# Moving row units, key transposes and a few products of ones in an eight-core hybrid SSD, attention and PEER block

## The chip, the cores and the metric

One Trainium2 chip, all 8 cores. Every core computes 64 of the 512 tokens and there is no exchange between cores: core c gets a window of 512 tokens that ends with its own 64, padded in front. The metric is device microseconds of the slowest core. All data are float32; the large products that must be exact are made as three passes over a high and a low part.

## The reference

One layer with two sub-layers, D = 1024, 512 tokens:

```
mod = silu(c) @ w_ada + b_ada                    # six vectors: shift, scale, gate, twice
h   = rms_norm(x, g_norm1) * (1 + sc1) + sh1
proj = h @ w_in     # z, x/B/C, dt | q, k, v, indexer q/k/w | gates s, a
ssd  = chunked SSD over silu(causal_dwconv(x/B/C)), gated with silu(z), normed
attn = softmax attention over the 128 keys that the indexer picks (QK norm, partial rotary)
merged = sigmoid(gate_s) * (ssd @ w_ssd_br) + sigmoid(gate_a) * (attn @ w_attn_br)
x = x + gt1 * (merged @ w_out)
h = rms_norm(x, g_norm2) * (1 + sc2) + sh2
x = x + gt2 * peer(h)     # 8 heads, product keys, top 16 of 128 x 128 experts: gathers of u, v
```

## The kernel before, in words

Five engines run programs written out by hand and joined by semaphores; each engine and each queue is in order. The work goes in these steps: the norm of x and the first two modulation vectors (units ada0), K and V for the window (kv), the indexer's q (qi) and small columns, then 20 tiles of the convolution's channels (b: 4 tiles of B, xs: 16 tiles of x), the own products for 64 tokens (q, c, z0, z1, gs, ga), attention heads, state products, and last the output projections, PEER's queries and the gathers.

**The ring.** Weights come in units of 512 KB through a ring of 8 places (L367, `load`). SP issues the loads in the order that `unit_names` writes out, and for unit i waits until unit i - 8 has been used: by TensorE (own products), by POOL's low part (tiles), by POOL's addition (rows). So one unit that is used late holds back everything behind it. The kv units have buffers of their own (`load_kv`), and L396 to L398 load three constants ahead of z0,0, when `tp_out` is 5.

**Tiles.** For tile m ACT makes the high part (`high_part`, L529, 128x1024), POOL the low part (`low_part`, L450), TensorE 24 matmuls (`tile`, L1464), ACT the first tap (L596) and DVE three further taps (L975), ACT the silu (L606). `first_tap(n)` ends with the high part of tile n + 2.

**Rows.** The 32 row units hold the parts of w_ada for the last four modulation vectors (gt1, sh2, sc2, gt2), eight units each. ACT multiplies a unit in place by its column of cT (`scaled_row`, L658; the first of every eight is done by POOL at L469 instead), POOL adds it to a sum (L473), and TensorE sums over the partitions with ones (`mod_row`, L1338). `ROWS_IN` says how many rows stand in each of the 16 stages of the main loop (`for t in range(NY)`), `ROW_TILES` after which stages TensorE makes the row product. Stage t has tile 4 + t (xs), two units of an own product (L1353) and the rows; in stages 6 to 13 there is an attention head too, and in stages 5, 9 and 13 the state of one group. On ACT the rows come at the end of a stage, behind its silu; in stages 6, 10 and 14 a square root follows (L686), and stages 7 to 13 begin with an exponential (L704).

**Around the tiles 0 to 3.** TensorE does tile 0, then the key transposes (`prep_t(0)` to `prep_t(2)`, L1477 and L1473) that wait for `k_ready`, the eight units of Q (`pair`, L1353), tile 1, C (L1501, waits for `tp_out` 2), the query transposes (`prep_t(3)`, `prep_t(4)`, wait for `q_ready`), the transposes of C, tile 2, the indexer's products, tile 3. ACT copies the transposes (`tp_evac`, L614) and Q (L621). DVE makes norm and rotation of the keys (`head_norm`, `rope`), dt and the decays (among them `rr`, L966), convolution 0, norm and rotation of the queries, convolution 1.

**The start.** ACT squares x in eight parts (L512), DVE adds them (L857), TensorE sums over the partitions (L1331) after `sq_pair`; the first modulation columns are L1375, and the broadcast of the root is one product of `ones` with `rms` (L1419, 128x512).

Of the kernel before, what the change touches and what calls it, by code (L numbers as in the profile page):

```python
# [19 lines left out]
OWN = T // CORES  # L20
# [4 lines left out]
SSD_H, SSD_P, SSD_G, SSD_N = 32, 64, 4, 128  # L25
D_SSD = SSD_H * SSD_P
NY = D_SSD // P
# [4 lines left out]
HH = AH // 2  # L32
# [23 lines left out]

OWN_PRODUCTS = ("z0", "z1", "gs", "ga")

ROW_TILES = (3, 8, 12)

ROWS_IN = (2, 2, 2, 1, 1, 3, 2, 3, 2, 3, 3, 3, 3, 0, 0, 0)
ROWS_TO = [2 + sum(ROWS_IN[:t]) for t in range(NY + 1)]

APART = SLOTS - 8
WHOLE = APART - 8
# [21 lines left out]
def unit_names():  # L87

    u = []
    for k in range(NK // 2):  # L90
        u += [("ada0", 4 * k + i) for i in range(4)] + [("kv", k)]
    rows = iter([("row", j) for j in range(4 * NK)])
    tiles = iter([("b", j) for j in range(4)] + [(f"xs{b}", j) for b in range(SSD_G) for j in range(4)])
    u += [("qi", j) for j in range(4)] + [next(tiles)] + [("q", j) for j in range(4)] + [next(tiles)] + [("q", j) for j in range(4, 8)]
    u += [("c", 0), ("c", 1), next(tiles), ("c", 2), ("c", 3), next(tiles), next(tiles), next(rows), next(tiles), next(rows)]
    for t in range(NY):
        own = OWN_PRODUCTS[t // 4]
        u += list(islice(tiles, 1)) + [(own, 2 * (t % 4)), (own, 2 * (t % 4) + 1)] + list(islice(rows, ROWS_IN[t]))
    u += [("br_a", j) for j in range(8)] + [("br_s", j) for j in range(16)]
    u += [("out", 4 * n + j) for n, j in OUT_UNITS] + [("pq", j) for j in range(8)]  # L100
    return u
# [44 lines left out]
def build(nc, A):  # L146
    F, R, U32, I32 = mybir.dt.float32, mybir.dt.float32r, mybir.dt.uint32, mybir.dt.int32
    ALU, ACT, AX = mybir.AluOpType, mybir.ActivationFunctionType, mybir.AxisListType
# [20 lines left out]
    ident, ones, tri, after = const("ident", [P, P]), const("ones", [P, P]), const("tri", [P, P]), const("after", [P, P])  # L169
# [19 lines left out]
    dt, ad, w_small = const("dt", [P, NT, SSD_H]), const("ad", [P, NT, SSD_H]), const("w_small", [P, NK, NSMALL])  # L189
# [8 lines left out]
    rms = at("rms", [P, T], 149)  # L198
# [74 lines left out]
    with ctx:  # L273
# [150 lines left out]
        def _(pool):  # L424
            step = Steps(pool, pool_step)
            for t, v in ((eps, EPS), (ident, 0.0), (ones, 1.0), (tri, 1.0), (after, 1.0), (fold, 0.0)):
                step(pool.memset(t[:], v))
            step(pool.iota(iota16[:], [[1, PK]], base=0, channel_multiplier=0, allow_small_or_imprecise_dtypes=True))
            step.wait()

# [74 lines left out]
        def _(act):  # L505
# [12 lines left out]
            def high_part(u):  # L518

                m = SPLIT[u]  # L520
                wait_unit(act, u)

                if m >= 2:
                    act.wait_ge(tile_done, m - 1)
                elif m:
                    act.wait_ge(kv_done, NK // 2 - 1 + NT)
                else:
                    act.wait_ge(kv_done, NK // 2 - 1)
                act.activation(whi[:, m % 2], unit(u), ACT.Copy).then_inc(w_hi, 1)  # L529
# [35 lines left out]
            for t in range(NT):  # L565
                act.wait_ge(kv_done, NK // 2 + t)
                act.activation(kk[:, t, 0:KVH].rearrange("p h d -> p (h d)"), bank[t][:, 0:256], ACT.Copy).then_inc(kv_out, 1)
                act.activation(vt[:, t], bank[t][:, 256:512], ACT.Copy).then_inc(kv_out, 1)
            high_part(tile_unit[1])
            act.wait_ge(rope_arg, 2)  # L570
            act.activation(cosT[:], cosT[:], ACT.Sin).then_inc(rope_done, 1)
            act.activation(sinT[:], sinT[:], ACT.Sin).then_inc(rope_done, 1)
# [6 lines left out]
            act.wait_ge(qi_done, 1)  # L579
            act.activation(qq[:, HH:].rearrange("p h d -> p (h d)"), bank[5][:, 0:256], ACT.Copy).then_inc(qi_out, 1)  # L580
            act.activation(wi[:], bank[5][:, 256:260], ACT.Copy, scale=float(IH ** -0.5)).then_inc(qi_out, 1)


            act.wait_ge(sp_dve, 1)
# [5 lines left out]
            def first_tap(n):  # L590

                m = NY + n if n < 4 else n - 4
                act.wait_ge(tile_done, n + 1)
                if n >= 2:
                    act.wait_ge(silu_done, n - 1)
                act.activation(cacc[:, n % 2], bank[n % 2][:], ACT.Identity, scale=convw[:, m, 3:4],  # L596
                               bias=convb[:, m:m + 1]).then_inc(tile_first, 1)
                if 0 < n < len(tile_unit) - 2:
                    high_part(tile_unit[n + 2])
# [14 lines left out]
                act.activation(tp_dst[n], bank[TP_BANK[n]][:, 0:w], ACT.Copy).then_inc(tp_out, 1)  # L614

            first_tap(0)
            high_part(tile_unit[2])
            for n in range(3):
                tp_evac(n)
            act.wait_ge(q_done, 1)  # L620
            act.activation(qq[:, 0:HH].rearrange("p h d -> p (h d)"), bank[6][:], ACT.Copy).then_inc(q_out, 1)  # L621
            act.wait_ge(mean_done, 2)
            act.activation(sm[:, 48:56], sm[:, 16:24], ACT.Sqrt).then_inc(root_done, 1)
            first_tap(1)
            act.wait_ge(c_done, 1)
            act.activation(ctok[:], bank[3][:], ACT.Copy).then_inc(c_first, 1)
# [27 lines left out]
            def scaled_row(j):  # L654

                if j % NK:
                    wait_unit(act, ("row", j))
                    act.activation(unit(("row", j)), unit(("row", j)), ACT.Copy, scale=cT[:, j % NK:j % NK + 1]).then_inc(row_scaled, 1)  # L658

            scaled_row(1)  # L660

            act.wait_ge(ixs_done, 1)
            for g in range(SSD_G):
# [139 lines left out]
        def _(dve):  # L803
# [117 lines left out]
            def rope(blocks):  # L921
# [8 lines left out]
                for x3, t, r0 in blocks:  # L930
# [32 lines left out]
            do(dve.tensor_copy(adz[0:64, NT - 1], ad[0:64, NT - 1]))  # L963
            dve.sem_inc(ad_done, 1)

            dve.tensor_tensor(rr[64:128], tri[64:128, 64:128].unsqueeze(1).to_broadcast([64, SSD_H, OWN]),  # L966
                              ad[64:128, 3].unsqueeze(2).to_broadcast([64, SSD_H, OWN]), ALU.mult).then_inc(ad_done, 1)


            def conv(n):  # L970

                m = NY + n if n < 4 else n - 4
                dve.wait_ge(tile_first, n + 1)
                for k in range(1, CONV_K):
                    ins = dve.scalar_tensor_tensor(cacc[:, n % 2, k:], bank[n % 2][:, 0:T - k], convw[:, m, 3 - k:4 - k],  # L975
                                                   cacc[:, n % 2, k:], ALU.mult, ALU.add)
                    if k < CONV_K - 1:
                        do(ins)
                    else:
                        ins.then_inc(conv_done, 1)  # L980
# [72 lines left out]
            dve.wait_ge(qi_out, 2)  # L1053
            rope([(qq[:], NT, (KVH + 1) * NT)])
            dve.sem_inc(q_ready, 1)
            conv(1)

            for f in range(SSD_G):
# [267 lines left out]
        @block.tensor  # L1326
        def _(pe):
            pe.wait_ge(consts_made, 1)
            pe.wait_ge(sq_pair, 1)
            for t in range(NT):  # L1330
                ins = pe.matmul(bank[7][:, t:t + 1], xsq[:, 0, t * P:(t + 1) * P], ones[:, 0:1], start=True, stop=True)  # L1331
# [13 lines left out]
            def pair(name, j, units, lhs, b, width=CW):  # L1345

                wait_unit(pe, (name, j))
                n = UW // (2 * width)
                w = unit((name, j)).rearrange("p (k h c) -> p k h c", k=n, h=2)
                for a in range(n):  # L1350
                    k = n * (j % units) + a
                    for h in range(2):
                        ins = pe.matmul(lo_hi(b, h)[:, 0:width], lhs(k), w[:, a, h], start=(k == 0), stop=(k == n * units - 1))  # L1353
                free(name, j, ins)
# [130 lines left out]
            pe.wait_ge(kv_out, 2 * NT)  # L1485
            tile(0)
            pe.wait_ge(small_out, 2)
            pe.wait_ge(k_ready, 1)
            for n in range(3):
                prep_t(n)  # L1490
            for j in range(8):
                pair("q", j, 8, own, bank[6])
            tile(1)

            pe.wait_ge(tp_out, 2)
# [397 lines left out]
```

## Time and profile before

| | us |
|---|---|
| runs of the kernel before, three | 577.48, 578.2, 565.02 (median 577.48) |
| profiled execution, its own time | 565.31 |
| its span on the slowest core (core 7) | 563.6 |
| spans of the eight cores | 551.6 to 563.6 |
| busy on core 7: TensorE, DVE, ACT, POOL | 406.2, 317.1, 217.3, 226.5 |

The span runs from the first to the last instruction of a core; the time of the execution is 1.7 us more than the longest span. Busy time is an average over steps with different limits, so the rows below are cut by stretch, by wait and by instruction.

### The profile page before, as it was taken

To read this page: it belongs to the slowest core of one execution; us is meant where nothing else is said; L and a number is where in the kernel's file an instruction comes from. 1 tells how busy PE (TensorE), PEld (TensorE's weight loads), DVE (VectorE), ACT (ScalarE), POOL (GpSimd) and SP (SyncE) were. 2 spreads that over 40 slices of the span, in tenths; PEclk is the share of its full clock that TensorE was granted. 3 is DMA by queue.
4 is the path that set the end of the run, shared out by engine and by line. 5 is a ranking of instruction groups with operands and counts; after the bars stand their busy time and mean duration, and the time that the engine had idled before them with its cause. 6 is when DMAs were issued, how large, how long until landed. Compare 5 with 4: busy or idle time off the path is not lost.

```text
span 563.6 us, 6382 instructions; the slowest of 8 cores (551.6 to 563.6 us)
## 1 busy us (share of the span) xinstructions
PE 406.2 (72%) x2220; PEld 230.0 (41%) x2220; DVE 317.1 (56%) x780; ACT 217.3 (39%) x377; POOL 226.5 (40%) x141
## 2 busy tenths in 40 slices
PE   0779998999979999999999999233445542334057
PEld 0437874567636566566574556111111110011012
DVE  2566565789877563464353235964495378447430
ACT  3345353584724697779724213220121012001010
POOL 1000111152965578568700000545634453348651
PEclk9998999999989999999999999768667676977569
DMA  7999629783598958759887996899999999999994
GB/s 200 332 326 332 183 83 297 219 295 144 161 324 261 305 199 315 232 190 293 261 287 247 332 321 237 258 338 336 337 343 335 336 331 341 336 331 319 335 338 174
DMA packets 35312, 157.29 MB, mean 279 GB/s; under 512 B 4048, under 2 KB 4176, under 8 KB 27984
## 3 DMA queue, kind: packets, MB, share of 16 engines
q1 hardware_dynamic: 24912, 89.76, 49.3%
q0 software_dynamic: 10368, 67.11, 35.3%
q8 instruction: 18, 0.29, 0.2%
q14 instruction: 14, 0.11, 0.1%
HBM read 156.60 MB, written 0.26 MB: 278 GB/s over the span
## 4 chain that ended last, share of the span: by engine, by line
PE 42%; DMA 32%; DVE 9%; issue 6%; ACT 5%; POOL 5%; SPq 0%; DVEq 0%; POOLq 0%; ACTq 0%
DMA row<-UV,idx 24%; PE bank L1464 12%; PE bank L1353 7%; PE bank L1793 4%; PE bank L1408 3%; DMA ring<-units 3%; POOL row L494 3%; PE bank L1562 3%; DMA kvw<-kv 3%; DMA xT<-xT 2%; POOL ada L473 2%; PE bank L1687 1%; PE bank L1447 1%; PE bank L1550 1%; ACT ring L658 1%
## 5 line engine op out<-in xcount | busy, mean ns | idle before, releaser
L1793 PE MATMUL bank<-row,place 128*64 128x512 f32 x256 | 83.3, 813 | 119.1 <-ACT place L790 119.1
L494 POOL DMA_INDIRECT row<-UV,idx x56 | 79.3, 1416 | 145.7 <-DVE idx L1257 71.2
L1297 DVE CUSTOM_DVE_ANT_0 row<-row,h 128x1024 f32<-128x1024 f32 x64 | 77.5, 1224 | 72.2 <-DMA row<-UV,idx 71.9
L450 POOL TENSOR_TENSOR wlo<-ring,whi 128x1024 fp32r<-128x1024 f32 x20 | 47.4, 2370 | 132.2 <-ACT whi L529 132.2
L1793 PEld LDWEIGHTS bank<-row,place 128*64 128x64 f32 x256 | 23.0, 187 | 178.8 <-ACT place L790 139.6
L473 POOL TENSOR_TENSOR ada<-ada,ring 128x1024 f32<-128x1024 f32 x28 | 67.8, 2422 | 23.8 <-ACT ring L658 21.3
L975 DVE SCALAR_TENSOR_TENSOR cacc<-bank,pack,cacc 128x511 f32<-128x511 f32 (+2 forms) x60 | 44.9, 749 | 38.7 <-ACT cacc L596 36.7
L1464 PE MATMUL bank<-hTh,whi 128*128 128x512 f32 x160 | 64.6, 404 | 0.0
L1464 PE MATMUL bank<-hTh,wlo 128*128 128x512 f32 x160 | 62.5, 390 | 0.0
L1464 PE MATMUL bank<-hTl,whi 128*128 128x512 f32 x160 | 62.5, 390 | 0.0
L783 ACT ACTIVATE gel<-dots 128x4 f32<-128x4 f32 x16 | 3.3, 206 | 135.5 <-DVE dots L1297 135.5
L1353 PE MATMUL bank<-ring,h_last 128*64 128x512 f32 (+1 forms) x192 | 43.0, 576 | 4.1 <-DMA ring<-units 4.1
L1464 PEld LDWEIGHTS bank<-hTh,whi 128*128 128x128 f32 x160 | 30.0, 188 | 19.3 <-issue 13.6
L500 POOL DMA_INDIRECT row<-UV,idx x16 | 24.9, 1555 | 21.9 <-DMA row<-UV,idx 11.4
L1464 PEld LDWEIGHTS bank<-hTh,wlo 128*128 128x128 f32 x160 | 30.0, 188 | 6.6
L1464 PEld LDWEIGHTS bank<-hTl,whi 128*128 128x128 f32 x160 | 30.1, 188 | 5.7
L658 ACT ACTIVATE ring<-ring,cT 128x1024 f32<-128x1024 f32 x28 | 30.5, 1139 | 2.3 <-DMA ring<-units 2.3
L529 ACT ACTIVATE whi<-ring 128x1024 fp32r<-128x1024 f32 x20 | 21.0, 1051 | 19.0 <-DMA ring<-units 19.0
L1105 DVE TENSOR_TENSOR xdec<-bank,wS 128x128 f32<-128x128 f32 x64 | 14.0, 281 | 19.7 <-PE bank L1575 16.2
L596 ACT ACTIVATE cacc<-bank,pack 128x512 f32<-128x512 f32 x20 | 15.5, 773 | 17.8 <-PE bank L1464 17.7
L1353 PEld LDWEIGHTS bank<-ring,h_last 128*64 128x64 f32 x192 | 12.6, 138 | 21.3 <-issue 14.1
L790 ACT ACTIVATE place<-fold,coef 128x64 f32<-128x64 f32 x64 | 17.2, 337 | 6.6 <-DVE coef L1309 4.1
(345 smaller groups left out, 636.0 us busy)
## 6 DMA issues: line engine op xcount, KB each, us to landing
ring<-units SPq DMA_DIRECT2D x149, 512.0 KB, 7.1
side<-side SPq DMA_DIRECT2D x7, 512.0 KB, 7.9
xT<-xT SPq DMA_DIRECT2D x4, 512.0 KB, 9.6
kvw<-kv SPq DMA_DIRECT2D x4, 512.0 KB, 15.2
row<-UV,idx POOLq DMA_INDIRECT x72, 21.1
rows<-rows SPq DMA_DIRECT2D x1, 1024.0 KB, 9.9
gssd<-g_ssd SPq DMA_DIRECT2D x1, 512.0 KB, 5.8
rows<-rows SPq DMA_DIRECT2D x1, 512.0 KB, 7.1
```

What stands on the lines that cost most here:

```text
L450: pool.tensor_tensor(wlo[m % 2][:], unit(u), whi[:, m % 2].bitcast(F), ALU.subtract).then_inc(w_lo, 1)
L473: pool.tensor_tensor(ada[row % 2][:], ada[row % 2][:], unit(u), ALU.add).then_inc(row_added, 1)
L494: pool.indirect_dma_start(out=rows[n % NB][:].rearrange("p h d -> p (h d)"), out_offset=None, in_=A["UV"], in_offset=bass.IndirectOffsetOn ...
L500: pool.indirect_dma_start(out=rows[n % NB][:, h], out_offset=None, in_=A["UV"].rearrange("n (h d) -> (n h) d", h=2), in_offset=bass.Indire ...
L529: act.activation(whi[:, m % 2], unit(u), ACT.Copy).then_inc(w_hi, 1)
L658: act.activation(unit(("row", j)), unit(("row", j)), ACT.Copy, scale=cT[:, j % NK:j % NK + 1]).then_inc(row_scaled, 1)
L790: act.activation(place[:, s % 8], fold[:, 0:OWN], ACT.Copy, scale=coef[:, s:s + 1]).then_inc(placed, 1)
L975: ins = dve.scalar_tensor_tensor(cacc[:, n % 2, k:], bank[n % 2][:, 0:T - k], convw[:, m, 3 - k:4 - k], cacc[:, n % 2, k:], ALU.mult, ALU.add)
L1297: dve.tensor_tensor_reduce(out=r, in0=r, in1=h2[:], scale=1.0, scalar=0.0, op0=ALU.mult, op1=ALU.add, accum_out=dots[:, s:s + 1]).then_inc ...
L1353: ins = pe.matmul(lo_hi(b, h)[:, 0:width], lhs(k), w[:, a, h], start=(k == 0), stop=(k == n * units - 1))
L1464: ins = pe.matmul(bank[n % 2][:], w[:, k], a[:, k], start=(k == 0 and i == 0), stop=(k == NK - 1 and i == 2))
L1793: ins = pe.matmul(lo_hi(bank[2], h), place[:, s % 8], rows[n % NB][:, 1, CW * h:CW * h + CW], start=(s == 0), stop=(s == SLOTS - 1))
```

## The change

Four edits. Rows: none stand ahead of the stages any more, the first five stages have two each, later ones up to three, and the first row product comes after stage 4 instead of stage 3. TensorE: the eight units of Q come ahead of the key transposes. ACT: the copy of Q comes ahead of those of the keys, the high part of tile 1 behind the copies for qi, that of tile 2 behind the query's root; DVE: the product `rr` comes behind `q_ready`. TensorE begins with seven products of ones, four when the constants are made and one each after the third, fifth and seventh square.

```diff
-ROW_TILES = (3, 8, 12)
-
-ROWS_IN = (2, 2, 2, 1, 1, 3, 2, 3, 2, 3, 3, 3, 3, 0, 0, 0)
-ROWS_TO = [2 + sum(ROWS_IN[:t]) for t in range(NY + 1)]
+ROW_TILES = (4, 8, 12)
+
+ROWS_IN = (2, 2, 2, 2, 2, 3, 3, 3, 3, 3, 3, 3, 1, 0, 0, 0)
+ROWS_TO = [sum(ROWS_IN[:t]) for t in range(NY + 1)]
...
-    u += [("c", 0), ("c", 1), next(tiles), ("c", 2), ("c", 3), next(tiles), next(tiles), next(rows), next(tiles), next(rows)]
+    u += [("c", 0), ("c", 1), next(tiles), ("c", 2), ("c", 3), next(tiles), next(tiles), next(tiles)]
...
+            step(pool.memset(rms[:], 1.0))
...
-            high_part(tile_unit[1])
             act.wait_ge(rope_arg, 2)
...
             act.activation(wi[:], bank[5][:, 256:260], ACT.Copy, scale=float(IH ** -0.5)).then_inc(qi_out, 1)
+            high_part(tile_unit[1])
...
             first_tap(0)
-            high_part(tile_unit[2])
+            act.wait_ge(q_done, 1)
+            act.activation(qq[:, 0:HH].rearrange("p h d -> p (h d)"), bank[6][:], ACT.Copy).then_inc(q_out, 1)
             for n in range(3):
                 tp_evac(n)
-            act.wait_ge(q_done, 1)
-            act.activation(qq[:, 0:HH].rearrange("p h d -> p (h d)"), bank[6][:], ACT.Copy).then_inc(q_out, 1)
             act.wait_ge(mean_done, 2)
             act.activation(sm[:, 48:56], sm[:, 16:24], ACT.Sqrt).then_inc(root_done, 1)
+            high_part(tile_unit[2])
             first_tap(1)
...
-            scaled_row(1)
...
-            dve.tensor_tensor(rr[64:128], tri[64:128, 64:128].unsqueeze(1).to_broadcast([64, SSD_H, OWN]),
-                              ad[64:128, 3].unsqueeze(2).to_broadcast([64, SSD_H, OWN]), ALU.mult).then_inc(ad_done, 1)
...
             dve.sem_inc(q_ready, 1)
+            dve.tensor_tensor(rr[64:128], tri[64:128, 64:128].unsqueeze(1).to_broadcast([64, SSD_H, OWN]),
+                              ad[64:128, 3].unsqueeze(2).to_broadcast([64, SSD_H, OWN]), ALU.mult).then_inc(ad_done, 1)
             conv(1)
...
             pe.wait_ge(consts_made, 1)
+            def keep_on():
+                pe.matmul(bank[6][:], ones[:], rms[:], start=True, stop=True)
+
+            for _ in range(4):
+                keep_on()
+            for k in (3, 5, 7):
+                pe.wait_ge(sq_done, k)
+                keep_on()
             pe.wait_ge(sq_pair, 1)
...
+            for j in range(8):
+                pair("q", j, 8, own, bank[6])
             pe.wait_ge(k_ready, 1)
             for n in range(3):
                 prep_t(n)
-            for j in range(8):
-                pair("q", j, 8, own, bank[6])
             tile(1)
```

## Rows read from the trace of the kernel before

**Rows 1.** Span and mean granted TensorE clock of two of the cores.

```profile
core 4: 551.6 us, clock 0.888
core 7: 563.6 us, clock 0.888
```

**Rows 2.** Stretches of core 7: busy PE, PEld, DVE, ACT, POOL; clock, DMA share, GB/s.

```profile
26.00:40.00 14.00, 11.68 (x96) 6.71 (x95) 10.17 (x20) 4.56 (x7) 0.00 (x0) 1.00 0.99 323
...
140.00:165.00 25.00, 20.86 (x88) 11.90 (x86) 21.46 (x57) 15.52 (x20) 22.48 (x10) 0.93 0.75 231
187.00:300.00 113.00, 110.81 (x622) 71.75 (x620) 57.64 (x124) 81.17 (x105) 67.42 (x30) 1.00 0.78 261
351.00:563.00 212.00, 88.46 (x326) 26.21 (x322) 116.57 (x313) 32.86 (x105) 104.17 (x72) 0.72 0.94 318
```

**Rows 3.** TensorE's waits from 90 to 108 us: total, times, longest.

```profile
PE bank L1501 <- ACT kT L614: 1.8, 1, 1.8
PE bank L1477 <- DVEq L1055: 1.3, 1, 1.3
```

**Rows 4.** Timeline of ACT around tile 2's high part: start us, us, what.

```profile
94.01 1.06 ACT L529 ACTIVATE whi<-ring 128x1024 fp32r<-128x1024 f32 x1 [10.76 <-DMA ring<-units]
...
96.40 0.61 ACT L621 ACTIVATE qq<-bank 128x512 f32<-128x512 f32 x1
```

**Rows 5.** The chain that ended last, 139 to 165 us: start us, us, what.

```profile
139.57 1.14 ACT ring L658
...
153.01 8.54 DMA ring<-units
...
163.56 1.59 PE bank L1338 x4
```

**Rows 6.** Timeline of TensorE, the own product of stage 3.

```profile
160.28 1.08 PE L1353 MATMUL bank<-ring,h_last 128*64 128x512 f32 x4 [3.91 <-DMA ring<-units]
161.59 1.98 PE L1353 MATMUL bank<-ring,h_last 128*64 128x512 f32 x4 [0.23 <-DMA ring<-units]
```

**Rows 7.** The chain that ended last, stages 7 to 13.

```profile
204.56 0.66 PE bank L1603 x4
...
209.81 5.67 PE bank L1464 x24
...
218.22 0.86 PE bank L1338 x4
...
220.83 5.67 PE bank L1464 x24
...
258.72 5.71 PE bank L1464 x24
...
269.78 5.67 PE bank L1464 x24
```

**Rows 8.** Timeline of SP's queue, the first load of a burst.

```profile
148.12 0.33 SPq L367 DMA_DIRECT2D ring<-units  x1
```

**Rows 9.** Timeline of ACT in stages 6 and 7.

```profile
198.59 2.18 ACT L658 ACTIVATE ring<-ring,cT 128x1024 f32<-128x1024 f32 x2
...
203.69 0.72 ACT L704 ACTIVATE pexp<-pm,sm 128x512 f32<-128x512 f32 x1
```

**Rows 10.** Timeline of TensorE at the start.

```profile
18.56 1.93 PE L1375 MATMUL bank<-ring,cTz 128*32 128x256 f32 x16
...
21.48 1.91 PE L1419 MATMUL bank<-rms,ones 128*128 128x512 f32 x2
...
34.80 1.07 PE L1366 MATMUL bank<-ring,cTz 128*32 128x256 f32 x16
```

**Rows 11.** The chain that ended last, the third load of kvw.

```profile
25.62 14.59 DMA kvw<-kv
```

**Rows 12.** Timeline of POOL and DVE in stages 5 and 6.

```profile
187.58 4.94 POOL L473 TENSOR_TENSOR ada<-ada,ring 128x1024 f32<-128x1024 f32 x2 [0.50 <-POOL ada L473]
...
190.57 2.50 DVE L1126 TENSOR_TENSOR y<-y,ytmp 64x512 f32<-64x512 f32 x1
```

## The prediction

> **What bounds the kernel now.** I read the spans of the cores first, then busy time by stretch, then the chain that ended last, and then, where the chain names a wait, the waits and the timelines of the engines on both sides of it. The slowest core is core 7 with 563.6 us, and core 4 needs 551.6 us [rows 1]. The stretches [rows 2] show the regimes. Up to 58 us the DMA engines are full (share 0.99 from 26 to 40 us) and TensorE waits for them. From 187 to 300 us it is busy for 110.81 of 113 us. From 351 us to the end the gathers keep the DMA engines at 0.94 and nothing of this change is there. So a microsecond is won only where TensorE has a gap between 82 and 187 us, or ahead of 58 us if the transfers let it; what is won there moves the gathers forward by as much.
>
> The gaps are named by the waits. In 90 to 108 us TensorE waits twice, 1.8 us at L1501 (products of C, waiting until ACT has copied kT) and 1.3 us at L1477 (query transposes, waiting for DVE's q_ready) [rows 3]. Both come from one place: ACT stands for 10.76 us at the high part of tile 2 (L529), whose weights land only at 94.0 us, and behind it in ACT's order are the copies of kT and of Q (96.40 us), and behind those DVE's norm and rotation [rows 4]. In 140 to 165 us the chain goes through POOL's row additions, then 8.54 us of transfer into the ring, and then TensorE's own product of stage 3 [rows 5]: SP may load z0,6 and z0,7 only when rows 4 and 5 have been added, which is why SP issues the last of them at 153.01 us. TensorE waits 3.9 and 0.2 us for these two units, and four products after the wait take 1.98 us that take 1.08 us just before and again later [rows 6]; the row product takes 1.59 us against 0.86 us later [rows 5, 7], and the granted clock over 140 to 165 us is 0.93 [rows 2], so one stretch of it is at 1.2 instead of 2.4 GHz.
>
> **Key transposes behind Q.** Q's eight units need only the last tokens and start where tile 0 ends, at 79.6 us, instead of 81.6 us; TensorE's total work in that stretch is the same. What moves is the release of the ring: weights of tile 2 land some 2 us sooner, at about 92 us. ACT now copies Q first (at about 86.6 us, not 96.4), then the key copies, then the root, and only then stands at tile 2. From ACT's copy of Q to q_ready it took some 8 us, two of them a DVE operation drawn out beside POOL's low part, so q_ready is at about 95 us, and the 2.29 us multiply for rr that was ahead of the convolutions now follows it, at leisure until its consumer after tile 3. The kT copies are done before tile 1 ends (94.2 us). Hence both waits go: C starts at 94.2 us and ends at 101.3 us, the query transposes follow at once, tile 2 starts at 102.7 instead of 105.8 us. Gain 1.8 + 1.3 = 3.1 us. The moved high part of tile 1 costs nothing: it now follows the copies of wi (about 75 us), its low part is ready near 78.5 us, and tile 1 starts at 88 us. With ACT no longer waiting there for a transfer, k_ready comes some 2 us earlier, also hidden. Bounds: 0 if another wait takes over at tile 2, 3.1 us and a few tenths at most, since TensorE's own work of the stretch is all that is then left.
>
> **Two rows in each of the first four tiles.** Stages 0 to 2 had two rows each with two ahead, now stages 0 to 3 have two each and none ahead. The place of rows in the ring against the own units is as before (own units of stage t wait for the rows of stage t-2), but their dates are not. ACT has one row copy (1.14 us) fewer in stage 0 and none ahead; POOL in stage 0 has one plain product and one addition where it had two additions. I follow it through the timelines of ACT, POOL and DVE with the durations they show (a row copy 1.14 us [rows 5], an addition 2.47 [rows 12], a first tap 0.66, a high part 1.05, a low part 2.4, a convolution 2.3): tile 5's first tap starts at about 137.6 us (was 141.65), the low part of xs0,3 is done at 142.5, rows 2 and 3 are added at 145.4 and 147.9 us, against 150.5 and 153.0 for rows 4 and 5. So z0,6 is issued 5 us sooner, while TensorE comes only 3.1 us sooner, at 153.3 us. In the trace z0,6 was first used at 160.28 us, 12.2 us after the first load of its burst of four was issued, at 148.1 [rows 6, 8]; from 142.5 us on that gives 154.7 us, a wait of 1.4 us; with less behind it in the queue it could be 152.8 us, no wait. I take 0.7 us of wait. The gain here is the wait of 4.1 us and the half clock's 1.0 us (1.98 less half of it) and 0.7 us (1.59 less 0.86), together 5.8, less 0.7: 5.1 us. The row product moves from stage 3 to stage 4, where eight rows are added by about 162.4 us and TensorE arrives at 163.4: no gain, no loss. What is late next is DVE: threshold and selection (5.3 us), convolution 8, the state inputs, the rest of the selection and the row addition put convolution 9 at about 171.8 us, against 180.5 before, so DVE allows 8.7 us in all, and the 3.1 + 5.1 = 8.2 us of TensorE fit below it.
>
> **The rows given back later.** Stages 6 and 8 get three rows instead of two, and in stages 6 and 10 ACT now copies three rows where it copied two (only rows that aren't the first of eight are copied). There ACT is just level with TensorE: it copies two rows from 198.59 us, loads two tables and makes the exponential at 203.69 us, and the transposes that need it start at 204.56 us, when tile 11 has just ended [rows 7, 9]. One copy more is 1.14 us; 0.15 us is slack; I take 1.0 us for each of the two, 2.0 us. Bounds 0 and 2.3 us. POOL has 2.4 us of low part and 3 x 2.45 us of rows in such a stage, 9.8 us. From tile to tile, stage 8 with two rows takes 11.0 us (209.81 to 220.83) and stage 12 with three rows 11.1 (258.72 to 269.78) [rows 7]; so POOL is hidden. Cover gone, it would cost 2.4 us a stage (a rival below). At the end stage 12 has one row instead of three; TensorE is the bound there, so nothing comes back.
>
> **Ones in front.** Seven products of 128x512 on TensorE, four from about 4.5 us on. One such product took 1.91 us at 21.48 us [rows 10]. If the clock never rises, seven take 13.4 us and, with their last waits, hold the sum of squares up by about 1.4 us; if it rises they take half and end before it. That TensorE is slow at the start can be seen: 16 products of one form take 1.93 us at 18.56 us and 1.07 us at 34.80 us [rows 10], although the clock column has 1.00 from the start. TensorE's work from 16.8 to 25.2 us is 8.2 us, so 4.1 us would be saved. But the next link of the chain is the third load of kvw, issued at 25.62 and landed at 40.2 us [rows 11], with the DMA engines full [rows 2]: the bytes ahead of it in the queue are the same, so it lands at 40.2 us whenever it is issued. I take 0, between a loss of 1.4 and a gain of 4.1 us. The added memset (four times the width of one that took 0.21 us) lies ahead of nothing late. The Trainium skill, "TensorE: Matmul & The Clock Gate", section "What's actually happening", says that the default state is the throttled one and that activity releases it; by that rule the ones do their work on the clock, and if the clock were the bound the result would be the first rival's time.
>
> **Sum.** The profiled execution took 565.3 us, its span is 563.6. 565.3 - 3.1 - 5.1 + 2.0 = 559.1 us. The runs shown go from 565.0 to 578.2 with a median of 577.5, so the profiled one is at their low end; I forecast against the profiled one, and a run like the upper ones would stand at 577.5 - 6.2 = 571.3 us. Core 4, the fastest, has least of both gaps and little to win, but at 551.6 us it doesn't set the time. 2% of the time, 11.3 us, is about what a measurement of this kernel can tell from no change.
>
> **Rivals.** (A) Larger gain: the load of kvw lands earlier because it is issued earlier. For it: the chain does pass through it. Against: a DMA share of 0.99. Price 4.1 us, time 555.0. Chance 0.10.
> (B) The stall of stage 3 moves and doesn't go: z0,6 and z0,7 still arrive after TensorE, which has come forward by the 3.1 us too, and the clock falls again. Then only the first term stays: 565.3 - 3.1 + 2.0 = 564.2. For it: 12.2 us from burst to use. Against: POOL's additions are 5 us sooner. Chance 0.18.
> (C) Slower: POOL becomes the bound of the three-row stages. The place is stages 5 to 11, now seven in a row; the point is where low part, three rows and the waits for ACT between them pass 11.0 us; the price is one addition, 2.4 us, in each: 16.8 us. 565.3 - 8.2 + 16.8 = 573.9. Against it: stage 12 with three rows runs at 11.1 us now. Chance 0.12.
> (D) DVE is held up by the added rows. A DVE operation with two SBUF operands in stage 6 took 2.50 us where its neighbours take 0.7, while POOL added two rows from 187.58 us [rows 12]. Two more such meetings, in stages 6 and 8, at 1.8 us: 562.7. Chance 0.08. By the Trainium skill, "SBUF — State Buffer", section "Who interferes with whom", a DVE instruction with two SBUF inputs and a GpSimd instruction that reads SBUF exclude each other for a whole instruction; the trace agrees in this row.
> My forecast keeps 0.52.
>
> **Numbers.** Faster by over 2% (under 554.0) holds half of A and a tail of the forecast, if ACT's copies cost nothing, the wait is nought and the clock drop of core 7 near 42 us goes too: 0.14. Slower by over 2% (over 576.6) is the far part of C: 0.05. Within: 0.81. The range is 554 to 572: down to below A, up to the forecast against the upper runs and to near C.
>
> **What would show it.** Right: tile 2 starts 3 us sooner with no wait at L1501 or L1477 (first term); the own product of stage 3 waits under 1.5 us and the clock near 160 us stays 1.00 (second); three copies in stages 6 and 10 and a TensorE gap of about 1 us behind each (third); kvw's third landing still at 40 us with the first products twice as fast (fourth). Wrong: landing near 36 us, a stage spacing over 11.5 us from stage 7 on, or a wait for transfers in stage 3 of 3 us and more.

## The result and the profile after

The ratio of after to before is 0.9948, with a 95% interval of 0.9927 to 0.997: about 2.9 us less, where 6.2 us less was forecast (559.1 to 565.3, a ratio of 0.989). Both are within the 2% that one measurement of this kernel can tell from no change. Over 22 runs of each, the medians are 574.61 us after (556.88 to 602.53) and 563.21 us before (559.91 to 578.2). In 14 of the 22 runs after (the profiled one, 574.2 us, among them, with its cores 0 and 1) and in 7 of those before, some cores were held at a lower clock; the ratio and the medians of the other runs, 559.1 and 561.7 us, leave these runs out, and the rows of after are those of core 7, which was not held. That 559.1 is also the forecast's number is luck: the forecast started from a profiled execution that was 3.6 us above the usual, and its difference was twice too large.

The cores come first (span, mean granted clock), against [rows 1]:

```profile
core 0: 572.5 us, clock 0.824
core 1: 572.2 us, clock 0.839
...
core 7: 556.5 us, clock 0.885
```

Core 7 has 7.1 us less than before: its tile 0 starts 4.0 us sooner, it takes 3.9 us less from tile 0 to tile 18, and 0.7 us more behind that.

**Around tile 2.** Of TensorE's two waits between 90 and 108 us [rows 3] none is left. The chain of core 7 (start us, us, what):

```profile
86.47 5.68 PE bank L1471 x24
92.14 6.87 PE bank L1508 x16
99.01 0.66 PE bank L1484 x6
99.67 0.13 issue
99.80 0.63 PE bank L1518 x4
100.42 5.49 PE bank L1471 x24
```

Tile 1 (L1471), the products of C (L1508), the query transposes (L1484) and tile 2 follow one another with 0.13 us between them. Tile 2 starts at 100.42 us; 105.8 was before and 102.7 was forecast. Of the 5.4 us, 4.0 come from tile 0, which starts at 70.1 us instead of 74.0; that varies between executions, as the table below shows. From tile 0 to tile 2 core 7 has 30.1 us instead of 31.5.

**Stages 1 to 4.** The same chain, further on:

```profile
126.80 5.32 DVE mT L1091 x4
...
135.04 1.13 ACT ring L659
...
151.22 2.37 POOL ada L474
...
153.61 8.68 DMA ring<-units
...
162.33 1.08 PE bank L1360 x4
163.41 0.86 PE bank L1345 x4
164.26 5.67 PE bank L1471 x24
```

It is the pattern of [rows 5] one stage later: a row is added by POOL, 8.68 us of transfer into the ring, then TensorE's own product, now z1,0 and z1,1 of stage 4. What TensorE waits for it is small; its waits from 138 to 166 us and its stretch from 140 to 165 us (columns as in [rows 2]) are

```profile
PE bank L1360 <- DMA ring<-units: 1.2, 3, 0.5
```

```profile
140.00:165.00 25.00, 23.81 (x107) 15.05 (x107) 22.11 (x51) 13.82 (x16) 22.82 (x10) 1.00 0.90 291
```

1.2 us in three waits, where [rows 6] has 4.1 us in two; TensorE is busy for 23.81 us instead of 20.86, and the granted clock is 1.00 instead of 0.93. The first line of the chain, DVE's multiplies of mT, stood in the chain before as well, on every core, but with 4.4 to 4.5 us instead of 5.3. On core 7 before:

```profile
132.18 4.46 DVE mT L1092 x4
```

**Stages 6, 7 and 10.** In stage 6 ACT copies three rows instead of two [rows 9], and the chain runs through them:

```profile
189.95 3.12 ACT ring L659 x3
...
196.00 0.82 ACT pexp L703 x2
...
196.87 0.66 PE bank L1610 x4
...
202.12 5.71 PE bank L1471 x24
```

```profile
PE bank L1610 <- ACT pexp L703: 1.1, 1, 1.1
```

Before, the chain ran through ACT's copies and its exponential here too, but the transposes of the exponential followed the tile at once [rows 7]; now they wait 1.1 us for it. Behind stage 10 it is the same (1.17 us at 245.69 us).

**The start.** Timeline of TensorE against [rows 10], and of ACT against [rows 11]:

```profile
15.97 1.07 PE L1382 MATMUL bank<-ring,cTz 128*32 128x256 f32 x16
```

```profile
37.36 1.06 ACT L538 ACTIVATE whi<-kvw 128x1024 fp32r<-128x1024 f32 x1 [2.42 <-DMA kvw<-kv]
```

The first products run at twice the speed. The second row is ACT's first operation on kvw's third load: it starts at 37.36 us, where the load landed at 40.2 before.

**Stage by stage.** Worked out from the traces: us from the start of one tile's product to that of the next, as the mean over the cores (of after, cores 2 to 7). T0 is the start of tile 0; "T0-T2" ends where tile 2 starts; "sum" is from tile 0 to tile 18. Stages 5, 8, 9, 12 and 13 take the same before and after within 0.1 us. The kernels below are in the table too.

```
kernel             T0  T0-T2   s1   s2   s3   s4   s6   s7  s10  s11    sum
before           72.1   30.9  9.9  8.9 12.4  8.0 11.2 11.0 11.5 11.0  208.3
after            70.5   29.0 10.7  8.0  8.6  9.7 11.5 12.1 10.3 12.1  205.3
e1_q_only        71.4   29.0  9.9  9.1 12.0  8.0 11.2 11.0 11.5 11.0  206.2
e2_rows_only     71.9   31.8 10.7  8.0  8.6  9.4 11.6 12.1 10.3 12.1  207.9
e3_ones_only     71.8   30.8  9.9  9.0 11.9  8.0 10.9 11.0 11.5 11.0  207.5
e4_no_ones       72.1   28.5 10.7  8.0  8.6  9.6 11.6 12.1 10.3 12.1  204.9
e5_two_rows      71.2   28.7 10.7  8.0  8.3  9.5 11.6 11.2 11.5 10.7  203.8
e6_four_rows     71.7   28.7 10.7  8.0  8.3  9.5 11.6 12.1 10.3 14.1  206.9
e7_row0_late     71.4   28.9  9.9  8.0  8.6  9.5 11.6 12.1 10.3 12.1  204.4
e8_both          71.5   28.8  9.9  8.0  8.2  9.4 11.7 11.0 11.5 10.7  202.7
e9_short_ninth   72.1   28.8  9.9  8.0  8.6  9.6 12.0 11.2 10.3 11.0  204.0
e10_three_first  72.8   29.2  9.9  8.8  9.7  9.6 11.6 11.0 10.3 11.0  205.6
e11_both_ones    71.8   28.9  9.9  8.0  8.6  9.4 11.5 11.0 11.5 10.7  203.1
e12_both_again   71.6   29.2  9.9  8.0  8.4  9.8 11.6 11.0 11.5 10.7  203.7
```

From before to after the sum falls by 3.0 us, and the ratio says 2.9: the change happens between tile 0 and tile 18, and this table is its account. In all thirteen kernels that are compared with before, what the sum lost and what the ratio says agree within 1 us.

### The profile page after: what moved, and what is told of

The parts are those of the page before. It is cut to its first block, busy times and chain, and to the rows that moved or that the text cites. A ratio compares the mean times of both kernels' runs of the same rounds, so it can differ in the third digit from the quotient of the medians.

```text
span 572.5 us, 6410 instructions; the slowest of 8 cores (549.3 to 572.5 us)
## 1 busy us (share of the span) xinstructions
PE 439.8 (77%) x2234; PEld 246.0 (43%) x2234; DVE 314.3 (55%) x780; ACT 217.8 (38%) x377; POOL 229.3 (40%) x142
## 4 chain that ended last, share of the span: by engine, by line
PE 51%; DMA 29%; issue 8%; POOL 6%; ACT 2%; DVE 2%; SPq 1%; POOLq 0%; DVEq 0%; ACTq 0%
DMA row<-UV,idx 22%; PE bank L1471 21%; PE bank L1360 10%; POOL row L495 3%; DMA kvw<-kv 3%; PE bank L1569 3%; POOL row L501 3%; DMA ring<-units 3%; PE bank L1415 2%; PE bank L1508 1%; PE bank L1694 1%; PE bank L1557 1%; PE bank L1454 1%; PE bank L1603 1%; DMA xT<-xT 1%
## 5 line engine op out<-in xcount | busy, mean ns | idle before, releaser
L1800 PE MATMUL bank<-row,place 128*64 128x512 f32 x256 | 90.7, 876 | 112.4 <-ACT place L789 112.2
L451 POOL TENSOR_TENSOR wlo<-ring,whi 128x1024 fp32r<-128x1024 f32 x20 | 48.7, 2435 | 141.7 <-ACT whi L530 141.7
L1800 PEld LDWEIGHTS bank<-row,place 128*64 128x64 f32 x256 | 24.5, 199 | 177.9 <-ACT place L789 134.5
L1471 PE MATMUL bank<-hTh,whi 128*128 128x512 f32 x160 | 69.2, 433 | 0.0
L1471 PE MATMUL bank<-hTh,wlo 128*128 128x512 f32 x160 | 67.0, 419 | 0.0
L1471 PE MATMUL bank<-hTl,whi 128*128 128x512 f32 x160 | 67.0, 419 | 0.0
L1360 PE MATMUL bank<-ring,h_last 128*64 128x512 f32 (+1 forms) x192 | 45.9, 610 | 0.0
L1471 PEld LDWEIGHTS bank<-hTh,whi 128*128 128x128 f32 x160 | 33.2, 207 | 20.3 <-issue 13.3
L1471 PEld LDWEIGHTS bank<-hTh,wlo 128*128 128x128 f32 x160 | 33.3, 208 | 6.8
L1471 PEld LDWEIGHTS bank<-hTl,whi 128*128 128x128 f32 x160 | 33.4, 208 | 6.0
L501 POOL DMA_INDIRECT row<-UV,idx x16 | 24.2, 1513 | 21.8 <-DMA row<-UV,idx 13.1
L659 ACT ACTIVATE ring<-ring,cT 128x1024 f32<-128x1024 f32 x28 | 30.4, 1135 | 0.0
```

The costliest lines, as they stand in the source:

```text
L451: pool.tensor_tensor(wlo[m % 2][:], unit(u), whi[:, m % 2].bitcast(F), ALU.subtract).then_inc(w_lo, 1)
L501: pool.indirect_dma_start(out=rows[n % NB][:, h], out_offset=None, in_=A["UV"].rearrange("n (h d) -> (n h) d", h=2), in_offset=bass.Indire ...
L1471: ins = pe.matmul(bank[n % 2][:], w[:, k], a[:, k], start=(k == 0 and i == 0), stop=(k == NK - 1 and i == 2))
L1800: ins = pe.matmul(lo_hi(bank[2], h), place[:, s % 8], rows[n % NB][:, 1, CW * h:CW * h + CW], start=(s == 0), stop=(s == SLOTS - 1))
```

## The experiments

Each ratio is to the kernel before, run beside it on the same chip: e1 to e4 on one chip, e5 to e8 on a second, e9 and e10 on the first again, e11 and e12 on a third.

**e1, e2 and e3: one part of the change each.** e1 is the kernel before with the products of Q ahead of the key transposes, and what goes with them on ACT and DVE. e2 is it with the rows alone:

```
-ROWS_IN = (2, 2, 2, 1, 1, 3, 2, 3, 2, 3, 3, 3, 3, 0, 0, 0)
-ROWS_TO = [2 + sum(ROWS_IN[:t]) for t in range(NY + 1)]
+ROWS_IN = (2, 2, 2, 2, 2, 3, 3, 3, 3, 3, 3, 3, 1, 0, 0, 0)
+ROWS_TO = [sum(ROWS_IN[:t]) for t in range(NY + 1)]
```

e3 is the kernel before with `keep_on` and the memset of rms alone, and e4 is the changed kernel without them.

> The before kernel with the Q edit alone (Q's units ahead of the key transposes, ACT's copies and high parts reordered, rr behind q_ready), rows and start as before. Theory: both TensorE waits between tile 0 and tile 2 go, tile 0 to tile 2 takes 28.5 us on every core without a clock drop (before: 28.3 to 34.3, mean 30.9), and stage 3 still waits for z0,6 and z0,7, on more cores than before since TensorE comes earlier. So most of the 2 us is lost again in stage 3: time 0 to 1.5 us under before. Rival (the stages after tile 3 just move forward with it): 2 to 3 us under before.

> The before kernel with the row edit alone. Theory: the wait of stage 3 goes wholly (stage 3 with 8.0 to 8.2 us, before 10.0 to 14.9), stage 4 takes 0.9 us more for the row product, stages 7 and 11 take 12.1 instead of 11.0 us because of ACT's third copy: in sum 0 to 2 us under before. Rival (the loss in stages 7 and 11 outweighs the gain on the typical core): 0 to 1.5 us over before.

> The before kernel with the seven products of ones alone. Theory (as predicted): TensorE's first products run twice as fast, but the third load of kvw lands when it did before (39.5 us as median of the cores) because the bytes ahead of it are the same; tile 0 starts at 72 us; time within 0.5 us of before. Rival A: the earlier issue of the load brings the landing forward by 2 to 4 us, tile 0 starts at 70 us and the time is 1.5 to 3 us lower.

> The changed kernel without the seven products of ones and their memset. Theory: same time as the changed kernel, 2.5 to 3 us under before, third kvw load landing as with the ones. Rival A: 1.5 us and more slower than the changed kernel, at 0 to 1.5 us under before, with tile 0 at 72 us.

Measured: e1 0.9949 (0.992 to 0.9977), e2 0.9992 (0.9956 to 1.0027), e3 0.9987 (0.9952 to 1.0022), e4 0.9924 (0.9893 to 0.9956). The waits of TensorE tell the mechanisms apart. In e1, from 90 to 108 us, there are none, and from 140 to 170 us on core 7:

```profile
PE bank L1353 <- DMA ring<-units: 3.9, 3, 2.8
```

In e2 the two waits of [rows 3] are there, and the transfer's is nearly gone (core 7):

```profile
PE bank L1499 <- ACT kT L614: 1.4, 1, 1.4
PE bank L1475 <- DVEq L1053: 1.3, 1, 1.3
```

```profile
PE bank L1351 <- DMA ring<-units: 1.0, 2, 0.8
```

So each wait belongs to one part of the change and goes with that part alone. But the times are unlike the forecast's terms: the part with the smaller term (3.1 us) has by itself about the ratio of the whole change, and the part with the larger one (5.1, less 2.0 given back) brings nothing that its interval can tell from nought. The table says why: e2 wins 0.9 us in stage 2 and 3.9 in stage 3, and pays 0.8 in stage 1, 1.4 in stage 4, 0.3 in stage 6, 1.0 in each of 7 and 11, and gets 1.2 back in stage 10: some 1.4 us are left of it. Its 31.8 us from tile 0 to tile 2, 0.9 above before, take most of that away again. This goes with the clock and not with the rows: in this stretch it fell to 1.2 GHz on cores 0, 1 and 7 of e2 (on core 1 twice; granted 0.79, 0.79 and 0.86 in stretches of 8, 8 and 12 us) and on core 5 alone before. Without these cores the mean of this stretch is 30.4 us in both. The ones bring nothing that can be told from nought, alone or taken out: the intervals of e4 and of the whole change overlap.

**e5 and e6: how many rows ACT copies.** Of e4, with two and with four rows in stages 6 and 10:

```
-ROWS_IN = (2, 2, 2, 2, 2, 3, 3, 3, 3, 3, 3, 3, 1, 0, 0, 0)
+ROWS_IN = (2, 2, 2, 2, 2, 3, 2, 3, 3, 3, 2, 3, 3, 0, 0, 0)   (e5)
+ROWS_IN = (2, 2, 2, 2, 2, 3, 4, 2, 3, 3, 4, 2, 1, 0, 0, 0)   (e6)
```

> The changed kernel without the ones, and two rows instead of three in stages 6 and 10 (two more in stage 12), so ACT copies two there. Theory (a third ACT copy of 1.1 us delays the exponential and TensorE behind it): stages 7 and 11, from tile to tile, come back from 12.1 to 11.0 us, 2.2 us in all. But the fourth row of each eight is then the last one of stage 9 again, a full addition of 2.4 us beside DVE's work for the state, and stage 10 goes from 10.3 back to 11.5 us. Net 1.0 us less up to the last tile, ratio to the kernel before about 0.991. Rival (POOL's additions bound these stages): stages 7 and 11 also come back, but stage 12 with three rows grows by about a microsecond and nothing is won, ratio 0.9925. Rival 2 (stages 7 and 11 are longer for something else, DVE for one): they stay at 12.1 us.

> The changed kernel without the ones, with four rows in stages 6 and 10 (one fewer in stages 7 and 11): in stage 10 ACT copies four rows, in stage 6 still three (the first of eight is done by POOL), while POOL adds four in both. If ACT's copies are the cause, stage 11 goes from 12.1 to 13.2 us and stage 7 stays at 12.1. If POOL's additions bound, both grow, by 1.2 to 2.4 us. If neither, both stay at 12.1 us. By the first the ratio to the kernel before is about 0.994 to 0.995, by the second 0.997 to 1.0.

Measured: e5 0.9931 (0.9902 to 0.996), e6 0.9961 (0.9936 to 0.9987). In e5 the chain of core 7 has two copies, and the exponential is ready as the tile ends:

```profile
187.19 2.08 ACT ring L658 x2
...
192.19 0.83 ACT pexp L702 x2
...
193.06 0.65 PE bank L1601 x4
```

Stage 7 comes back to 11.0 us (one core, whose clock fell near 190 us, had 12.3), stage 11 to 10.7, stage 12 takes 0.2 us more, and stage 10 goes back to 11.5; the sum is 1.1 us lower, where the theory had 1.0. Its ratio alone couldn't tell it from e4's. That stage 11 is below the 11.0 us of before has a reason that the expectation missed: the two rows of stage 10 are now rows 24 and 25, POOL makes row 24, and ACT copies one row there and not two. Timeline of ACT on core 4 of e5:

```profile
238.70 1.14 ACT L658 ACTIVATE ring<-ring,cT 128x1024 f32<-128x1024 f32 x1
```

In e6 stage 7, ahead of which POOL adds four rows and ACT still copies three, stays at 12.1 us, while stage 11, ahead of which ACT copies four, is 13.1 us on three cores: POOL is no bound, ACT's copies are, 1.0 us for each beyond two. The ratio is above the 0.994 to 0.995 of this theory because on the other five cores stage 11 takes 14.7 or 14.8 us. Timeline of TensorE, then the granted clock of the stretch, on such a core (0), and the clock on one of the three (2):

```profile
247.86 1.12 PE L1601 MATMUL bank<-ident,pexp 128*128 128x128 f32 x4 [2.21 <-ACT pexp L702]
```

```profile
245.00:254.00 9.00, 6.79 (x41) 3.78 (x42) 4.23 (x10) 8.93 (x13) 8.71 (x5) 0.81 0.74 245
```

```profile
241.00:250.00 9.00, 6.79 (x47) 3.70 (x47) 5.08 (x13) 8.91 (x14) 8.71 (x5) 1.00 0.78 266
```

All eight cores wait 2.2 us here. With this wait the clock was at 1.2 GHz for a while on five cores and not on three: 1.6 us on top of the wait. With the 1.1 us of after it fell on none in stage 11.

**e7 and e8: row 0 behind mT.** Of e4, POOL waits ahead of row 0 for DVE's four multiplies; e8 has this and the rows of e5:

```
+                            pool.wait_ge(m_done, 4)
                         pool.tensor_scalar(ada[row % 2][:], unit(u), cT[:, 0:1], ...
```

> The changed kernel without the ones, and POOL waits ahead of row 0 until DVE has made its four multiplies of mT. Theory (these multiplies, 64x512 x4, take 5.3 us instead of 4.5 because POOL's first row, a product of 128x1024, runs beside them, and TensorE waits for mT): they take 4.4 to 4.5 us, row 0 takes 1.1 us instead of 2.1, and stage 1 goes from 10.7 to 9.9 us, 0.8 us less up to the last tile, ratio to the kernel before about 0.991. Rival (POOL's low part ahead of it is what draws the multiplies out, or the rows are then late for stage 3): the multiplies stay at 5.3 us and stage 1 at 10.7, or stage 3 waits a microsecond more; ratio 0.9925 to 0.995.

> Both edits of this call together: two rows in stages 6 and 10, and row 0 behind the multiplies of mT, without the ones. If the two causes are separate, their gains add up: 1.0 and 0.8 us less up to the last tile than the changed kernel without the ones, ratio to the kernel before about 0.989. If either edit only moves a wait, it is 0.991 to 0.993.

Measured: e7 0.9926 (0.9899 to 0.9952), e8 0.9899 (0.9868 to 0.993). The multiplies and row 0 in after (core 7), and in e7 (core 0), timelines of DVE and of POOL:

```profile
126.80 5.32 DVE L1091 TENSOR_TENSOR mT<-mT,cbm 64x512 f32<-64x512 f32 x4
```

```profile
128.87 2.11 POOL L470 TENSOR_SCALAR ada<-ring,cT 128x1024 f32<-128x1024 f32 x1
```

```profile
127.12 4.47 DVE L1091 TENSOR_TENSOR mT<-mT,cbm 64x512 f32<-64x512 f32 x4
```

```profile
131.81 1.13 POOL L470 TENSOR_SCALAR ada<-ring,cT 128x1024 f32<-128x1024 f32 x1 [2.58 <-DVE mT L1091]
```

Beside each other the two lose 0.85 and 0.98 us, one behind the other nothing, and stage 1 goes from 10.7 to 9.9 us, although POOL's low part still runs beside the multiplies. The theory holds in the stage. In the whole time e7 can't be told from e4 (0.9924, on another chip): its sum is 0.5 us lower, as cores 5 and 7 took 30.1 us to tile 2 instead of 28.5. In e8 the two gains add up in the sum: 202.7, 2.2 us under e4, where 1.8 was expected.

**e9 and e10: two more dates.** Both on e8. e9 moves a row from stage 12 to stage 4, so that the short row 24 is stage 9's last again; e10 also moves a row from stage 2 to stage 0.

```
-ROWS_IN = (2, 2, 2, 2, 2, 3, 2, 3, 3, 3, 2, 3, 3, 0, 0, 0)
+ROWS_IN = (2, 2, 2, 2, 3, 3, 2, 3, 3, 3, 2, 3, 2, 0, 0, 0)   (e9)
+ROWS_IN = (3, 2, 1, 2, 3, 3, 2, 3, 3, 3, 2, 3, 2, 0, 0, 0)   (e10)
```

> As the kernel with both edits (two rows in stages 6 and 10, row 0 behind the multiplies of mT, no ones), but three rows in stage 4 and two in stage 12, so that row 24, the one that POOL makes as a short product, is the last row of stage 9 again. Theory (stage 10 takes 11.5 us instead of 10.3 because the full addition at the end of stage 9 runs beside DVE's last multiply of y, 2.66 us instead of 0.68): that multiply falls back to 0.7 us, stage 10 takes 10.3 to 10.4 us, all else stays, 1.2 us less up to the last tile than with both edits, ratio to the kernel before about 0.988. Rival (stage 10 is longer for another reason, or the third row of stage 4 stands in the way there): stage 10 stays at 11.5 us, or stage 4 or 5 is a microsecond longer; ratio 0.990 to 0.992.

> As the one before it in this call, but three rows in stage 0 and one in stage 2. In the changed kernel the wait for transfers sits in stage 4: its own units z1,0 and z1,1 may be loaded only when the second row of stage 2 is added, and they land 8.6 us later. Theory: with one row in stage 2 that date is 2.4 us sooner, TensorE waits for no transfer in stages 3 and 4, and stage 4 takes 8.9 us on every core (9.2 to 10.9 now), on the mean 0.5 us less. Rival (the third row of stage 0 delays the low part of tile 5 and with it stage 1 or 2, or stage 3's transfers): stages 1 to 3 grow by up to 2.4 us from tile to tile and nothing is won.

Measured: e9 0.9927 (0.9903 to 0.995), e10 0.9936 (0.9913 to 0.996). e9 did in stage 10 what it should (10.3 us). DVE's last two operations on y in stage 9, before and after on core 7, and the last in e9 on core 4, show it:

```profile
239.32 0.69 DVE L1126 TENSOR_TENSOR y<-y,ytmp 64x512 f32<-64x512 f32 x1
240.15 2.65 DVE L1129 TENSOR_TENSOR y<-y,z 64x512 f32<-64x512 f32 x1
```

```profile
231.66 1.48 DVE L1125 TENSOR_TENSOR y<-y,ytmp 64x512 f32<-64x512 f32 x1
233.29 0.68 DVE L1128 TENSOR_TENSOR y<-y,z 64x512 f32<-64x512 f32 x1
```

```profile
232.53 0.68 DVE L1128 TENSOR_TENSOR y<-y,z 64x512 f32<-64x512 f32 x1
```

Together 3.34 us before and 2.16 after: that is the 1.2 us that stage 10 gives back. But the rival came true as well. In e9 stage 5 takes 15.2 to 16.4 us on seven cores instead of 14.4, because TensorE waits for DVE's selection of rows; here DVE on core 4 in e8, then DVE, POOL and TensorE's wait on core 4 in e9:

```profile
170.81 0.43 DVE L1038 TENSOR_SCALAR mb<-selm 128x512 f32<-128x512 f32 x1
171.27 0.43 DVE L1039 TENSOR_SCALAR eqm<-pack 128x512 f32<-128x512 f32 x1
```

```profile
169.31 2.47 DVE L1038 TENSOR_SCALAR mb<-selm 128x512 f32<-128x512 f32 x1
171.81 2.46 DVE L1039 TENSOR_SCALAR eqm<-pack 128x512 f32<-128x512 f32 x1
```

```profile
166.26 5.24 POOL L474 TENSOR_TENSOR ada<-ada,ring 128x1024 f32<-128x1024 f32 x2 [1.04 <-ACT ring L659]
```

```profile
PE bank L1572 <- DVE rows L1045: 1.6, 1, 1.6
```

The two scalar operations of DVE take 4.1 us longer beside POOL's additional row and the low part behind it. What stage 10 won, stage 5 lost. On the eighth core stage 5 stays at 14.4 us, but TensorE waits 2.8 us for ACT's copy `pts` in stage 6, the granted clock is 0.57 from 191 to 199 us, and stages 6 and 7 take 14.5 and 12.6 us; with 0.4 us more in stage 3 and 0.2 in stage 4 the sum is 1.3 us above e8's. In e10 the third row of stage 0 is added only at 143.8 us on core 1, and the own units of stage 2 come 6.66 us later:

```profile
143.80 6.66 DMA ring<-units
...
150.50 1.08 PE bank L1352 x4
```

TensorE waits 3.1 us for them on that core, stages 2 and 3 are 0.8 and 1.1 us longer than in e9 on the mean, and stage 4 isn't shorter (9.6): the theory fell, the rival holds.

**e11 and e12: the ones again.** e12 is e8 unchanged, e11 is e8 with `keep_on` and the memset; both ran on one chip.

> The kernel with both edits (two rows in stages 6 and 10, row 0 behind the multiplies of mT), but with the ones and their memset in front, as the changed kernel has them. Theory (the ones are worth nothing; kvw's third load lands when the bytes ahead of it are through): the landing and the start of tile 0 differ by under half a microsecond in the median of the cores from the kernel of this call without ones, and the two ratios to the kernel before agree within their intervals, both about 0.990. Rival (the ones make the first products twice as fast, and with them the landing is 1.5 to 2 us earlier, 37.6 us in the one profile of the changed kernel against 39.5 before): tile 0 starts 1.5 us sooner than without them, ratio 0.987 against 0.990.

> The kernel with both edits and without the ones once more, as the companion of the one with ones on the same chip. Theory: 202.5 to 203 us from tile 0 to tile 18 on the mean of the cores, against 208.3 before, ratio to the kernel before 0.990 within 0.003. Rival (its first ratio of 0.9899 was luck, as the two kernels built on it came out at 0.9927 and 0.9936 on another chip): 0.993 or above, with the same 202.5 to 203 us.

Measured: e11 0.9906 (0.9873 to 0.9939), e12 0.9913 (0.9879 to 0.9946). The first products on core 0, with the ones and without:

```profile
16.60 1.07 PE L1383 MATMUL bank<-ring,cTz 128*32 128x256 f32 x16
```

```profile
17.30 1.93 PE L1374 MATMUL bank<-ring,cTz 128*32 128x256 f32 x16
```

Six of the eight cores have 1.07 us with the ones; without them all eight have 1.93. The third load of kvw lands at 39.1 us in the median of the cores with them and at 39.4 without, and tile 0 starts at 71.6 and 71.7 us. e12's sum is 203.7 us, above the 202.5 to 203 expected, since three cores had 30.1 to 30.6 us to tile 2. e8's ratio is confirmed within 0.0014.

## Why the prediction was right and wrong

**Key transposes behind Q (−3.1 us): right in mechanism, smaller in size.** On core 7, from whose rows the 3.1 us came, 31.5 us from tile 0 to tile 2 less 3.1 is 28.4, and 28.5 us is what nearly every core shows whose clock doesn't fall there, in e1 and in all kernels with this part. On the mean of the cores it is 1.9 us, and that is the mean of the waits that went: between 90 and 108 us they were 0.2 to 3.1 us on the eight cores before, 1.9 on the mean, and none after. On cores 3 and 7 of after the clock fell to 1.2 GHz at the start of tile 0, which makes 28.5 into 30.1; on core 5 of before (34.3 us) it had fallen twice.

**Two rows in each of the first four tiles (−5.1 us): the step that failed, in its size.** The stall goes as the timelines said: 1.2 us of waits are left where 0.7 was forecast, the clock stays at 1.00, and rival B (it moves and stays) falls, in part only, since the same link of row addition and 8.7 us of transfer now ends in stage 4. "No gain, no loss" for the move to stage 4 left out that TensorE meets z1,0 and z1,1 there. Over stages 2 to 4 core 7 has 30.9 us before and 26.6 after: 4.3 us. But the mean over the cores is 29.3 and 26.3: 3.0 us. Core 7 had waited 4.1 us for the ring there; over the eight cores it was 0.8 to 4.7 us, 3.1 on the mean, and after it is 1.0. The half clock, which the forecast priced at 1.7 us, was on four of the eight cores. And 0.8 us is lost in stage 1, which the forecast had not looked at: with none ahead, row 0 is added in stage 0, beside the multiplies of mT. Net 2.2 us; e2 and e7 show the two halves.

**The rows given back later (+2.0 us): right in its two places, 1.0 us in each of stages 7 and 11** (11.04 before, 12.08 after), and e5 and e6 show that it is ACT's copy. In stage 8 ACT copies three rows instead of two as well, and stage 9 takes 15.4 us as before. Left out was that the order of the short rows moves as well: stage 10 wins 1.2 us, because stage 9 now ends with a row that POOL makes in 1.13 us and not with a full addition beside DVE's last multiply. With 0.2 us more in stage 6, the whole is +1.1 us.

**Ones in front (0): right in the time.** The first products run twice as fast on most cores and the time doesn't change; rival A falls (e3, e4, e11 against e12). The third landing on core 7 of after, 37.4 us, is below the 40 us that the forecast gave as its sign, and 37.6 is the median of after's cores. No pair of kernels on one chip ties this to the ones: e3 has 39.2 us with them and e4 39.1 without, e11 39.1 and e12 39.4, and on the chip of e5 to e8, without ones, it is about 38.4. Why after has less still stays open.

**Rivals.** C (POOL bounds the three-row stages) falls: stages 8 and 9 take 26.4 us as before, and four rows in stage 6 add nothing behind it. D (DVE held up by added rows) came in another place than it was put: not in stages 6 and 8 (0.2 us and nothing), but in stage 1, at 0.8 us instead of 1.8 for each.

**The sum.** −1.9 (to tile 2), −3.0 (stages 2 to 4), +0.8 (stage 1), +1.1 (stages 6 to 11) makes −3.0 us, as the table has it, and −2.9 by the ratio. The sum of the prediction followed one core of one execution. The slowest core is another in each, and which one it is depends on more than this change: tile 0 starts between 69.4 and 74.7 us, and the part behind tile 18 differs by 2 to 8 us among the cores of one execution. In before the slowest four were cores 0, 3 and 7, whose clock fell near 160 us, and core 5, with 34.3 us to tile 2; in e4 no core has either: all take 204.1 to 205.2 us, and yet the slowest needs 561.0 us, as it starts last (74.0 us) and takes longest behind tile 18 (282.2 us, where another core has 276.9). What stays open is what sets these two.

## What to carry to other kernels

Where the slowest of several cores sets the time, price a stall by its mean over all cores' rows and not by the core that happened to be last: which core starts late, and on which cores the clock falls behind a wait, belongs to the execution. When work is moved to other stages, list for each stage it enters or leaves which operation of the neighbour engine now runs beside it, and whether the moved piece is a short or a long one: here these meetings (0.8 us in stage 1, 1.2 in stage 10, and in e9 1.1 in stage 5) were each about as large as what one of ACT's copies costs (1.0 us). Count too which engine makes each moved piece: e5's last gain in stage 11 is a row that ACT no longer copies. The version with the two repairs, e8, stands at 0.990 of the time before (0.9899 and 0.9913), where the change had 0.9948; the intervals touch, and it is the stage times that say the repairs are real. e9 and e10 show that one more shift of a row loses again what it wins.

## What the hardware showed that was not expected

**A scalar operation with one input, held up by POOL.** In e9 DVE's 128x512 operations of one input took 2.46 and 2.47 us instead of 0.43 beside POOL's work. The prediction had looked for operations with two inputs only. By the Trainium skill, "SBUF — State Buffer", section "Who interferes with whom", DVE's `tensor_scalar` can run in a two-port mode, and then DVE and GpSimd exclude each other: whichever issues first has the shared pair of ports for its whole instruction. The trace agrees: the first took 2.47 us beside the second of two additions (5.24 us for both), the second 2.46 us beside the low part of 2.55 us that followed.

**What a short wait does to the clock varies.** The same wait of 2.2 us in e6 came with a stretch at 1.2 GHz on five cores and with none on three. A fall in the first tiles costs 1.6 us (30.1 for 28.5), one in stage 11 1.6 to 1.7 us (14.7 for 13.1). Between 140 and 180 us the clock fell on four cores each of before, e1 and e3, on none in e2, e4 to e9, e11 and e12 and on none of the cores 2 to 7 of after, and on four again in e10, where TensorE waits for the ring once more.

**The ones don't hold the clock on every core.** Two of eight cores in e11 and in after, and three in e3, had 1.63 to 1.93 us for the first products in spite of them; the granted clock from 15 to 19 us was 0.53 and 0.55 on the two of after and 0.80 or more on the others. The Trainium skill, "TensorE: Matmul & The Clock Gate", section "What's actually happening", has activity release the clock; the six cores of e11 with 1.07 us agree with it.
